# Level scores of both directions from one product per 32-token block

### What is the reference?

```python
q = jax.nn.silu(hq)                                  # (tokens, 128) per direction and head
f = lb + (1.0 - lb) * jax.nn.sigmoid(fz); k = 1 - f  # the reference keeps log f
# score of query t and key s, s not after t in the direction of the scan
attn[t, s] = sum_k q[t, k] * k[s, k] * prod(f[s + 1 .. t], k)
o[t] = sum_s attn[t, s] * v[s] + q[t] * prod(f[.. t]) @ state
```

### What was edited?

Both directions of a level are computed by one product per block. A key row is mixed from the two directions: forward keys in the left halves, backward keys in the right halves. ScalarE copies it from `k[0]` and `k[1]` into `k_mixed`, once a level. The queries are mixed by the access pattern of the product itself: backward queries in left halves, forward ones in right halves; for this `q`, `f` and `k` become slices of one buffer. VectorE does the key products of both directions in one instruction, the query products in one, and the joining of totals in one; there is one masked copy a level instead of two. Of the scaled parts it does the keys first, where before the queries came first. The scores of a level, 40 products instead of two times 40, all come after the unit; none are issued in its middle any more. TensorE waits for ScalarE's copy as well as for VectorE.

```diff
-        q = [buf("q0", row, at_row(0)), buf("q1", row, at_row(2))]
-
-        f = [buf("f0", row, at_row(1)), buf("f1", row, at_row(3))]
-        k = [buf("k0", row, at_row(4)), buf("k1", row, at_row(5))]
+        qfk = buf("qfk", [P, 6, TOKENS], at_row(0))
+        ROW_Q1, ROW_F0, ROW_Q0, ROW_F1, ROW_K0, ROW_K1 = range(6)
+        q = [qfk[:, ROW_Q0, :], qfk[:, ROW_Q1, :]]
...
+        def in_rows(row, column, *dims):
+            return bass.AP(qfk, row * TOKENS + column, [[6 * TOKENS, P]] + [list(d) for d in dims])
+
+        k_mixed = buf("k_mixed", row, at_row(9))
...
+            def mix_keys(h, level):
+                size = 2 ** level
+                half = [(2 * size, TOKENS // (2 * size)), (1, size)]
+                nc.scalar.activation(bass.AP(k_mixed, 0, [[TOKENS, P], [size, 2]] + [list(d) for d in half]),
+                                     in_rows(ROW_K0, 0, ((ROW_K1 - ROW_K0) * TOKENS + size, 2), *half), ACT.Copy
+                                     ).then_inc(mixed_ready, 1)
+
             def mix(h, step):
+                if step == S_SELF:
+                    act.wait_ge(kf_ready, h * 4 + 4)
+                    if not first(h):
+                        act.wait_ge(scanned, h * 7)
+                    mix_keys(h, 0)
...
+                if S_LEVELS <= step < S_LEVELS + MASKED - 1:
+                    level = step - S_LEVELS
+                    act.wait_ge(qk_ready, h * QK_N + qk_count(level) + 1)
+                    mix_keys(h, level + 1)
...
-            def square_scores(h, name):
-                d = name[2]
-                for c in range(CHUNKS):
-                    for j in range(4):
-                        ins = nc.tensor.matmul(g.bank[bk.bank(name)][32 * j:32 * j + 32, c * 32:(c + 1) * 32],
-                                               blocks(k[d], c, 32, j), blocks(q[d], c, 32, j), start=True, stop=True)
-                bk.filled(ins, name)
...
-            def level_scores(h, level, d):
-                name = ("level", level, d)
+            def level_scores(h, level):
+                name, size = ("level", level), 2 ** level
                 bk.wait_free(pe, h, name)
-                pe.wait_ge(qk_ready, h * QK_N + qk_count(level, d))
-                square_scores(h, name)
-
-            def half_mix(h, step):
-                if S_LEVELS <= step < S_LEVELS + MASKED:
-                    level_scores(h, step - S_LEVELS, 0)
+                pe.wait_ge(mixed_ready, h * MASKED + level + 1)
+                pe.wait_ge(qk_ready, h * QK_N + qk_count(level))
+                for c in range(CHUNKS):
+                    for j in range(4):
+                        queries = in_rows(ROW_Q1, c * P + 32 * j, (2 * size, 16 // size),
+                                          ((ROW_Q0 - ROW_Q1) * TOKENS + size, 2), (1, size))
+                        ins = nc.tensor.matmul(g.bank[bk.bank(name)][32 * j:32 * j + 32, c * 32:(c + 1) * 32],
+                                               blocks(k_mixed, c, 32, j), queries, start=True, stop=True)
+                bk.filled(ins, name)
...
-                for d in range(DIRS):
...
-                    for t, half in ((q[d], 1 - d), (k[d], d)):
-                        part = t[:, :].rearrange("p (n two b) -> p n two b", two=2, b=size)[:, :, half, :]
-                        nc.vector.tensor_tensor(part, part, totals[:, :, 1 - half, 0:1].broadcast_to([P, pairs, size]),
-                                                ALU.mult).then_inc(qk_ready, 1)
...
+                half = [(2 * size, pairs), (1, size)]
+                keys = in_rows(ROW_K0, 0, ((ROW_K1 - ROW_K0) * TOKENS + size, 2), *half)
+                queries = in_rows(ROW_Q1, 0, ((ROW_Q0 - ROW_Q1) * TOKENS + size, 2), *half)
+                spread = [(2 * size, pairs), (0, size)]
+                key_totals = in_rows(ROW_F0, size, ((ROW_F1 - ROW_F0) * TOKENS - size, 2), *spread)
+                query_totals = in_rows(ROW_F1, size, ((ROW_F0 - ROW_F1) * TOKENS - size, 2), *spread)
+                nc.vector.tensor_tensor(keys, keys, key_totals, ALU.mult).then_inc(qk_ready, 1)
+                nc.vector.tensor_tensor(queries, queries, query_totals, ALU.mult).then_inc(qk_ready, 1)
+                dve.wait_ge(qk_ready, h * QK_N + qk_count(level + 1))
+                both = lambda column: in_rows(ROW_F0, column, ((ROW_F1 - ROW_F0) * TOKENS, DIRS), (2 * size, pairs))
+                nc.vector.tensor_tensor(both(0), both(0), both(size), ALU.mult).then_inc(tot_ready, 1)
+                if level < MASKED:
+                    name, mask = ("level", level), 1 + level
+                    bk.wait_read(dve, h, ("level", level - 1) if level else ("diag",))
+                    bk.read(nc.vector.copy_predicated(
+                        diag[:, :, :], masks[:, mask:mask + 1, :].bitcast(I32).broadcast_to([P, CHUNKS, 32]),
+                        g.bank[bk.bank(name)][:, 0:CHUNKS * 32].rearrange("p (c t) -> p c t", t=32)), name)
```

More of the change, by code:

```diff
@@ L55 @@
 MASKED = 5
-MASKS = 1 + DIRS * MASKED
+MASKS = 1 + MASKED
 POS_COLS = 4 * (LAT // GRID_W) + 4 * GRID_W
@@ L520, in __init__ @@
         for l in range(MASKED):
-            uses += [("level", l, 0)]
             if l + S_LEVELS == S_TURN:
                 uses += [("vt", n) for n in range(3)]
-            uses += [("level", l, 1)]
+            uses += [("level", l)]
         uses += [("half32",), ("half64", 0), ("half64", 1)]
@@ L1482, in projections_and_mixers @@
         at_row = lambda i: 122 + 5 * i
-        q = [buf("q0", row, at_row(0)), buf("q1", row, at_row(2))]
-        f = [buf("f0", row, at_row(1)), buf("f1", row, at_row(3))]
-        k = [buf("k0", row, at_row(4)), buf("k1", row, at_row(5))]
+        qfk = buf("qfk", [P, 6, TOKENS], at_row(0))
+        ROW_Q1, ROW_F0, ROW_Q0, ROW_F1, ROW_K0, ROW_K1 = range(6)
+        q = [qfk[:, ROW_Q0, :], qfk[:, ROW_Q1, :]]
+        f = [qfk[:, ROW_F0, :], qfk[:, ROW_F1, :]]
+        k = [qfk[:, ROW_K0, :], qfk[:, ROW_K1, :]]
+        def in_rows(row, column, *dims):
+            return bass.AP(qfk, row * TOKENS + column, [[6 * TOKENS, P]] + [list(d) for d in dims])
+        k_mixed = buf("k_mixed", row, at_row(9))
         v = buf("v", row, at_row(6))
@@ L1537, in projections_and_mixers @@
         kf_ready, qk_ready, tot_ready, placed = sem("kf_ready"), sem("qk_ready"), sem("tot_ready"), sem("placed")
+        mixed_ready = sem("mixed_ready")
         state_step, squared, rstd_ready, vecs_ready = (
@@ L1553, in projections_and_mixers @@
             sem("late_in"), sem("late_w_hi_ready"), sem("late_w_lo_ready"), sem("late_hi_ready"), sem("late_lo_ready"))
-        QK_N = 2 + LEVELS * DIRS * 2
+        QK_N = 2 + LEVELS * DIRS
         def spills(h, t):
@@ L1562, in wait_evicted, with qk_count, turns @@
             eng.wait_ge(staged[t % 2], (h * (PER_HEAD // 2) + t // 2) * 3 + 3)
-        def qk_count(level, d):
-            return 1 + d if level == 0 else 2 + (2 * (level - 1) + d) * 2 + 2
-        def turns(eng, project, mix, out, half=None):
+        def qk_count(level):
+            return 2 + DIRS * level
+        def turns(eng, project, mix, out):
             def with_step(h, u, last, h_mix, step):
[L1571 to L1574, removed]
+                project(h, u, last)
                 mix(h_mix, step)
@@ L1588, in turns @@
                 out(step)
-                if half is not None:
-                    half(HEADS - 1, step)
                 mix(HEADS - 1, step)
@@ L1853, in mix @@
                         bk.read(ins, ("half64", part))
-                    bk.wait_read(act, h, ("level", MASKED - 1, 1))
+                    bk.wait_read(act, h, ("level", MASKED - 1))
                     for j in range(4):
@@ L1941, in blocks, with project @@
                 return tensor[:, c * P + size * j:c * P + size * j + size]
-            def project(h, u, last, between=lambda: None):
+            def project(h, u, last):
                 j, b = divmod(u, 3)
@@ L1957, in project @@
                     for kt in range(KT):
-                        if kt == KT // 2:
-                            between()
                         ins = exact_product(nc, g.bank[u % 2][:, 0:(CTX + 2, 512, 512)[b]], ring.hi[:, s, kt * P:(kt + 1) * P],
@@ L1963, in project @@
                     ins.then_inc(used[s] if b == 2 else unit_full[b], 1)
-                else:
-                    between()
                 if u == 0 and not first(h):
@@ L2027, in mix @@
                 if S_LEVELS <= step < S_LEVELS + MASKED:
-                    level_scores(h, step - S_LEVELS, 1)
+                    level_scores(h, step - S_LEVELS)
                 if step == S_HALF32:
                     bk.wait_free(pe, h, ("half32",))
-                    pe.wait_ge(qk_ready, h * QK_N + qk_count(MASKED, 1))
+                    pe.wait_ge(qk_ready, h * QK_N + qk_count(MASKED))
                     for c in range(CHUNKS):
@@ L2040, in mix @@
                 if step == S_HALF64:
```

(15 more changed lines are left out.)

### What does the profiler show before the change?

How to read it: one execution, slowest core, us unless ns; L and a number is a source line. 1 busy time by engine, 2 the same in 40 slices (tenths; PEclk the granted TensorE clock), 3 DMA queues, 4 the chain that set the end, 5 groups by cost and what they waited for, 6 DMA issues and landing times.

```text
span 1699.0 us, 30283 instructions
## 1 busy us (share of the span) xinstructions
PE 1639.3 (96%) x12956; PEld 1375.0 (81%) x12956; DVE 971.8 (57%) x1366; ACT 671.0 (39%) x978; POOL 0.2 (0%) x4
## 2 busy tenths in 40 slices
PE   7999999999989998998999999999999999999997
PEld 5787787788778876776788888888878888888886
DVE  7514635755555556667886666666575444444437
ACT  4433337433923481255764454454431221022103
POOL 0000000000000000000000000000000000000000
PEclk7999999999999999999999999999999999999999
DMA  9541323232433337231322232222471222022103
GB/s 368 193 172 54 105 84 127 83 108 83 150 104 101 100 112 276 63 109 53 149 97 84 99 111 74 99 105 98 164 277 50 112 112 95 16 111 111 56 1 124
DMA packets 64381, 195.05 MB, mean 115 GB/s; under 512 B 8593, under 2 KB 18833, under 8 KB 64017
## 3 DMA queue, kind: packets, MB, share of 16 engines
q1 hardware_dynamic: 61536, 182.73, 30.2%
q10 hardware_dynamic: 2736, 10.73, 1.6%
HBM read 137.85 MB, written 55.58 MB: 114 GB/s over the span
## 4 chain that ended last, share of the span: by engine, by line
PE 50%; DVE 1%; DMA 1%; ACT 0%; issue 0%; SPq 0%; DVEq 0%
PE bank L96 16%; PE bank L97 16%; PE bank L98 16%; DMA hid_raw<-hidden 0%; PE bank L1311 0%; DVE hid_lo L1120 0%; PE bank L753 0%; DMA hidden<-c 0%; DVE x L1382 0%; DVE y_tok L1410 0%; DVE down_lo L1126 0%; SPq L1096 0%; DVE c L932 0%; DVE c L934 0%; PE bank L866 0%
## 5 line engine op out<-in xcount | busy, mean ns | idle before, releaser
L96 PE MATMUL bank<-hid_hi,down_lo 128*128 128x512 f32 (+1 forms) x768 | 273.3, 356 | 3.1 <-DVE x L1382 1.5
L97 PE MATMUL bank<-hid_lo,down_hi 128*128 128x512 f32 (+1 forms) x768 | 272.4, 355 | 0.0
L98 PE MATMUL bank<-hid_hi,down_hi 128*128 128x512 f32 (+1 forms) x768 | 271.6, 354 | 0.0
L1382 DVE SCALAR_TENSOR_TENSOR x<-bank,mod,x 128x512 f32<-128x512 f32 (+1 forms) x216 | 142.2, 661 | 222.4 <-PE bank L98 222.3
L96 PE MATMUL bank<-h_lat_hi,in_lo 128*128 128x512 f32 x512 | 208.6, 407 | 5.0 <-DVE h_lat_lo L402 5.0
L98 PE MATMUL bank<-h_lat_hi,in_hi 128*128 128x512 f32 x512 | 200.6, 392 | 0.0
L97 PE MATMUL bank<-h_lat_lo,in_hi 128*128 128x512 f32 x512 | 200.3, 391 | 0.0
L96 PEld LDWEIGHTS bank<-hid_hi,down_lo 128*128 128x128 f32 x768 | 145.2, 189 | 25.6 <-DVE x L1382 2.7
L98 PEld LDWEIGHTS bank<-hid_hi,down_hi 128*128 128x128 f32 x768 | 145.0, 189 | 20.4
L97 PEld LDWEIGHTS bank<-hid_lo,down_hi 128*128 128x128 f32 x768 | 145.3, 189 | 19.9
L1109 ACT ACTIVATE hid_hi<-hid_raw 128x1280 fp32r<-128x1280 f32 x32 | 40.7, 1274 | 297.6 <-DMA hid_raw<-hidden 297.6
(11 more groups left out here) (265 smaller groups left out, 3295.9 us busy)
## 6 DMA issues: line engine op xcount, KB each, us to landing
hid_raw<-hidden SPq DMA_DIRECT2D x32, 640.0 KB, 7.2
in_raw<-in_w_in SPq DMA_DIRECT2D x32, 512.0 KB, 6.7
mx_ada_raw<-in_w_ada_rest SPq DMA_DIRECT2D x32, 512.0 KB, 4.7
up_raw<-in_w_ff SPq DMA_DIRECT2D x32, 512.0 KB, 4.2
hidden<-c SPq DMA_DIRECT2D x64, 256.0 KB, 2.0
down_raw<-in_w_ff SPq DMA_DIRECT2D x32, 512.0 KB, 7.2
proj<-mx_stage ACTq DMA_DIRECT2D x16, 640.0 KB, 6.1
x<-x_scratch SPq DMA_DIRECT2D x16, 640.0 KB, 5.8
```

The source lines that it names most:

```text
L96: nc.tensor.matmul(out, w_lo, x_hi, start=start, stop=False)
L97: nc.tensor.matmul(out, w_hi, x_lo, start=False, stop=False)
L98: return nc.tensor.matmul(out, w_hi, x_hi, start=False, stop=stop)
L1382: nc.vector.scalar_tensor_tensor(xs, self.unit_bank(u)[:, 0:tn], g.m(40 + m, int(b > 0)), xs, ALU.mult, ALU.add).then_inc(self.unit_added[ ...
```

### How long did it take before?

| | us |
|---|---|
| time, median of 3 runs (1703.04 to 1710.02) | 1704.35 |
| profiled execution: span | 1699.0 |
| TensorE busy (PE) | 1639.3, 96% |
| TensorE weight load (PEld) | 1375.0, 81% |
| VectorE busy (DVE) | 971.8, 57% |
| ScalarE busy (ACT) | 671.0, 39% |
| share of PE in the chain that ended last | 50% |

### Faster or slower?

Run time went down by 2.6%.

The changed kernel takes 1660.15 us (median of 4 runs, 1658.22 to 1662.32) against 1707.18 us for the kernel before, timed beside it (4 runs, 1703.04 to 1712.16): a ratio of 0.974, 95% interval 0.9717 to 0.9763. The span of the profiled execution falls from 1699.0 to 1656.4 us, by 42.6 us.

A forecast was written before the change was run, and what follows sets the result against it. The prediction took TensorE, busy for 96% of the span, to bound the kernel. Gains of 28.5 us at most, less 8 us for the new chain and 5 us for slower query reading, gave about 15 us: 1690 us, between 1677 and 1705.

The forecast's parts named there:

- the work: At TensorE's level products: halving their count was to save half of their 38.2 us of busy time, 19.1 us.
- the stalls: TensorE's idle time before the level products, 18.8 us, was to shrink with the instructions by half, 9.4 us.
- strided queries: At the level products: queries alternating between two rows, element by element at the lowest level, were to read slower, costing 5 us.
- the chain through ScalarE: At every level: scores, VectorE's key product, ScalarE's mixed-row copy, next scores; mostly hidden, 2 us a head allowed, 8 us.

### Why was the prediction right in its direction and too small?

**The main cause.** The gain is the halved count of tiny products on TensorE, in work and in stalls for instructions. With each level's 40 products issued twice in the changed kernel, and nothing else altered, it took 1712.6 us instead of 1660.15, 52.4 us more; the kernel before with all its scores issued behind the unit took 1712.4. So count alone makes up the whole difference, and on balance the merged VectorE work and ScalarE's copy of mixed keys add or cost nothing that shows.

**Right: the work.** The forecast took half of the 38.2 us that the level products kept TensorE busy, 19.1 us. It fell to 19.2 us, by 19.0.

**Wrong: the stalls.** This is the step that failed. The forecast counted half of the 18.8 us of idle time before these products, 9.4 us, as if every product carried its share, and so put the gain from work and stalls at 28.5 us at most. The idle time fell to 1.5 us, by 17.3, and two stalls of the same kind before other products, 3.1 and 1.0 us, went as well: 21.4 us in place of 9.4. The stalls are not proportional to the count; they come when a burst is long and dense. Idle time at these lines, over all levels, was 1.5 us with 40 products a level behind a projection unit, 9.1 us with 40 spread over half of the unit and 40 behind it, 18.8 us with 40 in its middle and 40 behind it, and 25.5 to 26.2 us with 80 in a row. That it is the supply of instructions rests on two things. Each stall of over 0.4 us without a visible releaser ended 0.8 to 1.6 us after a packet on the instruction queue had landed, in the traces of the kernel before, of the changed kernel and of the four variants of them that were run. And 40 more products with one column in place of 32 brought the stalls back in full (28.9 us idle, 1719.1 us). No run changed the supply with the products left as they were.

The Trainium skill, "Runtime: NRT & Kernel Launch", section "Instruction fetch mechanics", says that instructions are refilled in blocks of 16 KiB and that crossing a block boundary is "mostly hidden". The traces agree on the block (1.23 MB in 75 packets, 16.4 KB each) and on "mostly": the kernel before had 11 such stalls over 0.4 us for 87 packets on that queue. But in and around bursts of tiny products the refill was not hidden: the stalls took 21.9 us in all, 18.1 of them before tiny products.

**Wrong: strided queries.** The 5 us set aside for reading queries from two rows in turn were hardly needed: 19.2 us / 1600 records is 12.0 ns a record, against 38.2 / 3200, 11.9 ns, with contiguous queries. Something is paid at the first level, where the rows alternate element by element: an unbroken burst of 40 products took 1.06 us there, 0.90 us at the second and 0.89 us with contiguous queries. As an estimate from these, that is 0.17 us for each of four heads, 0.7 us.

**Nearly right in size, wrong in place: the chain through ScalarE.** For the new chain (scores, VectorE's product of the keys, ScalarE's copy, next scores) 8 us were set aside; 5.9 us were paid. None of it is at the levels: TensorE's level products wait for nothing but 1.4 us of issue. It is paid four times, 1.3 to 2.0 us each, where ScalarE's copy of the modulation rows stands behind its copy of the mixed keys.

**Left out of the sum: the clock.** Stalls of some microseconds can be followed by products at the lower of the two granted clocks (0.63 us for 512 columns in place of 0.39, behind stalls of 2.06 and 4.26 us with every product issued twice). The mean granted clock of the whole span shows it, for the kernel before and then after:

```profile
core 0: 1699.0 us, clock 0.988
```

```profile
core 0: 1656.4 us, clock 0.992
```

With every product issued twice it was 0.979. As an estimate from these rows, the lower clock took at most (1 - 0.988) x 1699.0 = 20.4 us before and (1 - 0.992) x 1656.4 = 13.3 us after, about 7.1 us less. Part of that is not the change's: in the first of the page's 40 slices, which the change does not touch, the clock was 0.7 before and 0.8 after.

**The sum as measured.** 19.0 (work) + 17.3 + 4.1 (stalls) - 5.9 (modulation rows) = 34.5 us of the 42.6 us between the two profiled spans. Of the remaining 8.1 us, 6.9 are busy time of TensorE on other lines: its busy time fell by 25.9 us (1639.3 to 1613.4), of which the level products make 19.0. That is about what the estimate gives for the clock, but 1.9 of it lie in the turning of the input at the kernel's start (16.4 to 14.5 us for the same 80 records), which the change does not touch. How much of the rest is the change's was not isolated; single profiled executions differ. What decides when a block of instructions is asked for is not seen in the traces and stays open.

### What carries over to other kernels?

In these traces, idle time whose releaser is "issue" in the middle of a run of tiny products is a wait for instructions. It is not proportional to their number: cutting a dense burst in half can remove nearly all of it, and spreading the burst removes a good part. On a TensorE-bound stretch, count instructions as well as columns, and pay for fewer products with copies on engines that have slack.

### What did the runs show of the hardware that was not expected?

A product of one moving column took TensorE as long as one of 32: 20.6 against 20.3 us for 1600 records in the same kernel. Reading the 32 columns from two rows in turn cost nothing in runs of two elements or more (0.90 against 0.89 us for a burst of 40 products); element by element the burst took 1.06 us. A stall for instructions lasted 1.86 us where no data moved and 4.1 to 4.3 us where transfers ran at 155 to 192 GB/s; but another lasted 1.89 us at 197 GB/s, and in the two long ones the instruction packet started 1.6 us or more after TensorE had fallen still. Through the longest of them and behind it the granted clock stood at 0.50, as it had since a stall of 2.06 us just before, and 512-column products took 0.63 us in place of 0.39. Forty tiny products cut into four batches between wide ones took 31.6 us for 1600 records, half as much again as in a row (20.4 us).
